# Expert loops of two transformer blocks: the output product of the previous expert placed ahead of the pick of the next pair's tokens

### What is the reference?

```python
def hier_moe(h, w_group, b_group, w_expert, b_expert, w1, w3, w2):   # D = 1024, D_EXPERT = 512
    ...                                     # router: 1 of 4 groups, then 2 of its 8 experts
    buf = jnp.zeros((n_rows, d), h.dtype).at[dest].set(h[stok])      # tokens in order of their expert
    ...
    def expert_block(args):
        xb, e = args
        return (jax.nn.silu(xb @ w1[e]) * (xb @ w3[e])) @ w2[e]

    yb = lax.map(expert_block, (buf.reshape(n_blk, BLK, d), blk_e))
    y = yb.reshape(n_rows, d)[dest] * sw[:, None].astype(h.dtype)
    return jnp.zeros_like(h).at[stok].add(y)

def hier_moe_2(h, ..., w_gate_e, w_up_e, w_down_e):                  # D_EXPERT_2 = 256
    ...
    for e in range(N_EXPERTS_2):
        a = jax.nn.silu(h @ w_gate_e[e]) * (h @ w_up_e[e])
        y = y + gates[:, e:e + 1] * (a @ w_down_e[e])
    return y
```

### What was edited?

In the loop over pairs of steps, `expert_out` of the step before is issued ahead of `pair_T`: in the first half of the loop body for all three stages, in the second half for the third stage alone. The order on the other engines, all waits and all products are the same.

```diff
                     s = i * 2 + 1
                     hidden(mo, s, 1, 2, i, s if mo.small else None)
+                    expert_out(mo, i * 2, 4, i)
                     pair_T(mo, i * 2 + 2 if mo.small else i + 1)
-                    expert_out(mo, i * 2, 4, i)
                     act_T(mo, s)
 
                     s = i * 2 + 2
                     hidden(mo, s, 0, 5, i, s if mo.small else i + 1)
+                    expert_out(mo, i * 2 + 1, 7, i)
                     if mo.small:
                         pair_T(mo, i * 2 + 3)
-                    expert_out(mo, i * 2 + 1, 7, i)
                     act_T(mo, s)
```

### Where does the old version spend its time?

The page is one execution under the profiler, slowest core; times in us unless marked ns, Lnnn a source line. Parts: engine busy times, 40 slices in busy tenths (PEclk is TensorE's granted clock), DMA queues, the critical chain, the costliest instruction groups (busy, mean ns, idle before and its releaser), DMA issues.

```text
span 2225.9 us, 30307 instructions
## 1 busy us (share of the span) xinstructions
PE 1911.0 (86%) x11975; PEld 1134.9 (51%) x11975; DVE 718.5 (32%) x1814; ACT 389.8 (18%) x865; POOL 20.5 (1%) x39
## 2 busy tenths in 40 slices
PE   6978887999999995799967998888884976899995
PEld 3434444666666653344534655444552754466652
DVE  2766546211111112760655111101113375422111
ACT  2125521000000001211421000000002122111111
POOL 0000000000000001000000000000000000000000
PEclk9989997999999998899988999999997998899997
DMA  9526604799999996812835999999995445479993
GB/s 295 213 76 221 196 0 152 302 429 426 426 427 427 427 426 257 302 61 72 323 151 191 395 428 425 428 428 426 428 426 211 156 143 235 162 297 423 423 423 139
DMA packets 134559, 656.32 MB, mean 295 GB/s; under 512 B 17624, under 2 KB 23231, under 8 KB 88926
## 3 DMA queue, kind: packets, MB, share of 16 engines
q1 hardware_dynamic: 114848, 621.42, 69.4%
q10 hardware_dynamic: 17342, 25.65, 3.3%
q0 software_dynamic: 2304, 8.39, 1.1%
HBM read 629.22 MB, written 26.21 MB: 294 GB/s over the span
## 4 chain that ended last, share of the span: by engine, by line
PE 56%; DMA 27%; DVE 11%; ACT 3%; issue 2%; SPq 0%; ACTq 0%; POOL 0%; DVEq 0%; POOLq 0%
DMA ring<-in_w_dram 22%; PE PS L1053 10%; PE PS L819 8%; PE PS L1094 6%; PE PS L1029 6%; PE PS L997 5%; PE PS L1061 4%; DMA ring<-in_w_up_e_dram 3%; PE PS L738 2%; PE PS L1100 2%; PE PS L1192 1%; PE PS L948 1%; PE PS L925 1%; PE PS L753 1%; PE PS L878 1%
## 5 line engine op out<-in xcount | busy, mean ns | idle before, releaser
L1053 PE MATMUL PS<-ring,WK 128*64 128x256 f32 x3968 | 448.6, 381 | 37.8 <-DMA ring<-in_w_dram 35.0
L1053 PEld LDWEIGHTS PS<-ring,WK 128*64 128x64 f32 x3968 | 276.7, 137 | 192.8 <-DMA ring<-in_w_dram 52.6
L2101 DVE TENSOR_TENSOR WK<-PS,WK 128x256 f32<-128x256 f32 x80 | 34.0, 425 | 804.6 <-PE PS L1053 657.9
L1029 PE MATMUL PS<-WK,QT 128*128 128x128 f32 x2048 | 248.1, 282 | 8.3 <-DVE WK L2064 8.3
L1029 PEld LDWEIGHTS PS<-WK,QT 128*128 128x128 f32 x2048 | 238.9, 196 | 26.1 <-issue 17.3
L1094 PE MATMUL PS<-ring,WK 128*64 128x512 f32 x1008 | 229.2, 596 | 25.5 <-DMA ring<-in_w_dram 23.6
L1294 ACT ACTIVATE V<-PS 128x512 f32<-128x512 f32 (+3 forms) x120 | 76.7, 639 | 847.9 <-PE PS L1094 640.9
L819 PE MATMUL PS<-ring,HT 128*128 128x512 f32 x512 | 223.7, 592 | 0.0
L819 PEld LDWEIGHTS PS<-ring,HT 128*128 128x128 f32 x512 | 95.4, 190 | 111.0 <-issue 111.0
L1094 PEld LDWEIGHTS PS<-ring,WK 128*64 128x64 f32 x1008 | 70.9, 137 | 143.3 <-issue 134.6
L2090 DVE COPY WK<-PS 128x1024 f32<-128x1024 f32 x48 | 58.8, 1225 | 197.5 <-PE PS L1029 197.5
(11 more groups left out here) (304 smaller groups left out, 1737.7 us busy)
## 6 DMA issues: line engine op xcount, KB each, us to landing
ring<-in_w_dram SPq DMA_DIRECT2D x187, 2048.0 KB, 24.0
ring<-in_w_mod_dram SPq DMA_DIRECT2D x24, 2048.0 KB, 8.2
ring<-in_w_gate_e_dram SPq DMA_DIRECT2D x30, 1024.0 KB, 14.3
ring<-in_w_up_e_dram SPq DMA_DIRECT2D x30, 1024.0 KB, 16.9
ring<-in_w_down_e_dram SPq DMA_DIRECT2D x15, 2048.0 KB, 19.4
ring<-in_w_ada_dram SPq DMA_DIRECT2D x12, 2048.0 KB, 9.4
ybuf<-V ACTq DMA_DIRECT2D x128, 128.0 KB, 7.6
ring<-in_w_in_c_dram SPq DMA_DIRECT2D x6, 2048.0 KB, 19.2
```

The costliest lines, as they stand in the source:

```text
L1029: ins = pe.matmul(PS[:, B_T + k // 4, (k % 4) * P:(k % 4) * P + P], lhsT=Q4[:, t, k * P:(k + 1) * P], rhs=PICK[:, t, :], start=(t == 0), s ...
L1053: ins = pe.matmul(PS[64 * h:64 * h + 64, B_H1 + g, 0:256], lhsT=XT[:, k, 64 * par:64 * par + 64], rhs=wv[:, k, 256 * h:256 * h + 256], sta ...
```

### What were the times without the change?

| | |
|---|---|
| time before, median of 3 | 2227.05 us (2226.55 to 2231.69) |
| profiled execution | 2227.65 us, span 2225.9 us |
| TensorE matmul (PE) busy | 1911.0 us, 86% |
| TensorE weight load (PEld) busy | 1134.9 us, 51% |
| VectorE (DVE) busy | 718.5 us, 32% |
| ScalarE (ACT) busy | 389.8 us, 18% |
| DMA | 656.32 MB, mean 295 GB/s |
| chain that ended last | PE 56%, DMA 27%, DVE 11% |

### What was predicted before the run?

The weight stream (DMA) or TensorE was taken to set the pace of the expert loops. About 6 us kept in stage one, 7 in stage three and none in stage two made +13 us: 2240 us, between 2230 and 2250.

### What happened to the run time?

New time over old: 1.006, so slower.

The changed kernel took 2242.68 us (median of 6, 2240.27 to 2249.68), the one before 2230.24 us in the same comparison (6 runs): 12.4 us more, a ratio of 1.006 with a 95% interval of 1.0045 to 1.0076. It is slower, by 10 to 17 us.

A forecast was written before the change was run, and what follows sets the result against it.

The forecast's parts named there:

- An exposed copy of about 1.1 us: Before the next hidden product, TensorE waits on VectorE's copy: 1.39 us less about 0.3 covered by the transpose, about 1.1 left.
- The weight stream hides most of it: In the expert loops, DMA pace absorbs added TensorE time: wholly in stage two; stages one and three only drain less lag.
- A pair of the first stage at 30.1 us: First stage: TensorE's time per pair of experts rises from 29.0 to 30.1 us, still under the DMA's 30.6.
- a step of the third at 15.85 us: Third stage: each of 14 steps takes TensorE 15.85 us, against 16.1 us of DMA.
- the pace of the weight stream in the first stage: First stage: DMA needs 30.6 us a pair; TensorE drains about 7 of 13 us lag over 15 pairs, about 6 stay.
- 10 us behind, 3 caught up and 7 kept: Third stage: TensorE starts about 10 us behind the stream, drains 3 us over 14 steps, and about 7 us stay.
- The second stage was to swallow all: Second stage: TensorE's slack of some 4 us a pair swallows the wait on the copy.
- the total of 13 us: All three stages: about 6 us left in the first and 7 us in the third, about +13 us in sum.
- The strongest case for no slowdown: DMA pace limits everywhere, remaining lag overlapped by the last held experts and after: near 2228 us; chance within 0.3% 0.16.

### Why was the prediction right, and which of its terms were off?

**The cause.** The change made TensorE wait for VectorE's copy of the picked tokens. In these three stages TensorE picks the tokens of the next experts, VectorE copies them out of PSUM, and TensorE's next hidden product needs the copy. Before, an output product (3.65 us) stood between the pick and that hidden product and hid the copy (1.23 us); after, only a transpose of 0.38 us does. The wait is 1.10 us in each of 15 pairs of experts of the first and of the second stage and 1.31 us on average in the third stage's 14 steps, 51 us in all. It adds 41 us to TensorE's time (measured with the weight stream out of the way) and not 51, since the new order gives back some 10 us elsewhere. Of these 41 us, 29.5 take the place of waits for the weight stream, and 11.6 us reach the end: 3.9, 0.1 and 7.6 us in the three stages. The time rose by 12.4 us, from 2230.24 to 2242.68 us (ratio 1.006, 1.0045 to 1.0076).

**An exposed copy of about 1.1 us: right.** The trace shows 1.10 us. With the output product split in two, half ahead of the pick and half behind it so that it covers the copy, the third stage went from 234.5 back to 226.9 us, exactly as before the change, and the first from 459.3 to 457.5 us (before the change 455.4). So in the third stage it is the wait, and not the earlier start of the product, that costs. In the first stage the trace of the changed kernel says it: TensorE waits 16.5 us for the copy there and not at all for weights, and every pair takes 30.08 us for 29.21. The split kernel's pair is back at 29.22 us wherever TensorE waits for no weights; the 2.1 us that it keeps are further waits for weights, ahead of the early half.

**The weight stream hides most of it: right, and shown directly.** With half the bytes of every weight tile loaded, so that the stream never sets the pace, the same change of order cost 12.9, 13.1 and 15.1 us in the three stages and 39.3 us of time (2156.46 to 2195.77 us). With whole tiles 9.0, 13.0 and 7.5 us of that are hidden: TensorE used to wait for weights in those places, and now waits for the copy instead.

**A pair of the first stage at 30.1 us, a step of the third at 15.85 us: right.** A pair takes 30.08 us, and a step (2204.9 - 1982.9) / 14 = 15.86 us. Two errors cancel in this: the prediction added the whole 1.1 us to a pair of 29.0 us, but the pair before took 29.21 us and the order costs 0.87 us. The rest of the wait is given back where TensorE passes from one kind of product to another: hidden product to pick was 7.06 us from start to start and hidden product to output product is 6.96; pick to output product was 7.34 and pick to transpose is 7.25; output product to transpose was 3.58 and output product to pick is 3.53.

**The term that was mis-sized: the pace of the weight stream in the first stage.** The prediction let TensorE start 13 us behind the stream, catch up 7 us over 15 pairs of 30.6 us and keep 6. The 30.6 us came from counting matmuls in 60 us; the six pairs that the stream paced before the change took 30.73 us on average. So TensorE started 9 x (30.73 - 29.21) = 13.7 us behind (before the change it had caught up at about 668 us, not 645). With the change it caught up 15 x (30.73 - 30.08) = 9.8 us and kept 3.9 us. In the third stage the prediction had 10 us behind, 3 caught up and 7 kept. A step at the stream's pace took 16.12 us, and one at TensorE's 14.78: eight such steps and a ninth of 15.57 us make 11.3 us behind, 14 x (16.12 - 15.86) = 3.6 us are caught up, and 7.6 us are kept. The second stage was to swallow all, and 0.1 us was left. The errors of opposite sign, 6 for 3.9 and 7 for 7.6, left the total of 13 us near the 11.6 us of the stages and the 12.4 us of the time, which is partly luck. The forecast of 2240 us was these 13 us on the 2227.05 us known then; in the comparison the kernel before took 2230.24 us.

**The strongest case for no slowdown** was that the DMA pace is the limit everywhere and the lag left is hidden later. The first half holds for the second stage alone (452.3 and 452.4 us), where TensorE still waits 40.8 us for weights after the change. In the first and third TensorE waits for no weights after the change, reaches the last expert, whose first weights are held outside the ring, 3.9 and 7.6 us later, and the 12.4 us of the whole time show that this was not made up behind it.

The Trainium skill, page "Perfetto Trace Analysis", section "Optimization Strategy" (of "Identifying Performance Opportunities"), says that a kernel can have several regimes whose most contended engine changes over time, and to look for gaps within the regime of interest. The trace agrees: before the change the first stage ran at TensorE's pace up to about 668 us (472 matmuls in 60 us) and at the stream's after it (447), and the one change cost 3.9, 0.1 and 7.6 us in three loops of the same code.

**What stays open:** some 0.8 us of the 12.4 us, and everything outside the loops. The changed kernel's profiled execution was its slowest; it spent 10.3 us more outside the loops than that of the kernel before, while the two kernels with half the bytes of each weight tile differ by 1.1 us there. Ahead of the first stage the program is the same in all kernels, and yet that stage's first hidden product began at 396.5 to 403.4 us in six profiled executions; so a few us between single executions here are not the change's.

### What carries over to other kernels?

A copy that another engine must make between two TensorE products is free while independent TensorE work longer than the copy stands behind the product that feeds it; here 3.65 us did it, 0.38 us did not, and half a product (1.9 us) did. What such a wait costs is what it adds to TensorE's work, less the waits for the stream that it replaces, stage by stage: 51 us of waits added 41 us and cost 11.6 us. Once those are used up, every further us counts in full: with the copy made twice the waits grew by 16.9 us in the first and in the third stage, and the stages by 25.4 and 18.6 us, the rest being a lower clock behind some of the waits (8.4 and 1.7 us). Where an early piece of work waits for a transfer of its own, moving it costs there too: 2.1 us in the first stage with the product split.

### What did the hardware show that was not expected?

- A wait of 1.10 us ahead of each pair's hidden product left the granted clock at 1.00 in every stretch of the first stage read here. With the doubled copy the wait was 2.23 us, and behind five of the fifteen waits in the first stage and eleven of the fifteen in the second the granted clock fell to its lower level (0.50, 1.2 of 2.4 GHz) for a short while; the next product took 8.81 us for 7.13 us. Ahead of one such fall TensorE had done a pick and a transpose, had stood idle for 2.23 us and had started the next product at 523.59 us; the clock was at 0.50 from 525.50 to 527.50 us. The same wait at 618.90 us had no such effect, and neither had fourteen waits of 2.41 to 2.53 us in the third stage, so the length of the wait alone does not decide it. The page "TensorE: Matmul & The Clock Gate" of the Trainium skill, section "What's actually happening", says that a clock gate passes only some of the array's clock pulses, by how busy the array has been recently. The trace agrees with the two levels, and with a fall that follows idle time.
- The order of kinds of product alone changes TensorE's time a little: 29.21 us for a pair before, and 30.08 - 1.10 = 28.98 us of it without the wait in the new order. Splitting one product in two around the pick changed nothing (29.22 us).
- With half the bytes of each weight tile the DMA engines' share fell from 1.01 to 0.67, though they moved 227 GB/s instead of 424 (410 to 840 us, order of before).
